# Weight splits in halves beside attention, and both column halves of the last expert's down products ahead of both sends, in a hybrid attention and mixture-of-experts block

### What does this kernel compute?

```python
n = rmsnorm(h, g_mix)                                   # 512 tokens x 1024
z = n @ w_in                                            # all projections of three mixers, and gate logits
y_na  = neighbourhood_attention(q_na, k_na, v_na, rpb)  # 8 heads of 64, window 8 x 16
y_mla = latent_attention(...)                           # 8 heads, low-rank q and kv
y_mem = memory_attention(q_mem, mem, ...)               # 4 heads of 128, 256 memory tokens
merged = g0 * (y_na @ w_o_na) + g1 * (y_mla @ w_o_mla) + g2 * (y_mem @ w_o_mem)
h = h + merged @ w_out
# 16 experts; each takes its best 64 tokens
xs = rmsnorm(h, g_ffn)[idx]
y = (silu(xs @ w_gate[e]) * (xs @ w_up[e])) @ w_down[e]
h = h + scatter_add(y * gain, idx)
return rmsnorm(h, g_final)
```

### What was edited?

In the plan, a split that is woven between attention units is cut into two halves rather than four quarters, again one piece behind each unit. For the last expert, TensorE makes the down products of both column halves before it sends either; before, the second chunk of the second half was made between the two sends. ScalarE now makes `ye2_hi` ahead of its four squares of the first half (before, behind three of them). VectorE makes `ye2_lo` ahead of the four adds of the first half and the four gains (before, behind them all). The two loops over `gain_first_half` name the same four calls in the same order as the one loop before.

```diff
                 if any(later[0] == "unit" for later in steps[n + 1:n + 6]):
-                    queued = [("split", st[1] + 2, q, q + 1) for q in range(QUARTERS)]
+                    queued = [("split", st[1] + 2, q, q + 2) for q in range(0, QUARTERS, 2)]
                 else:
                     ordered.append(("split", st[1] + 2, 0, QUARTERS))
...
-            for t in range(TB - 1):
-                square_half(0, t)
             act.wait_ge(down_mm, N_EXP + 1)
             act.activation(ye2_hi[:], bank[5][:], ACT.Copy, scale=slot_gain[:, N_EXP - 1:N_EXP]).then_inc(y_hi_ready, 1)
-            square_half(0, TB - 1)
+            for t in range(TB):
+                square_half(0, t)
             act.wait_ge(fin_bias, 1)
...
             last_down_half(0, (0, 1))
-            last_down_half(1, (0,))
+            last_down_half(1, (0, 1))
             send_half(0)
-            last_down_half(1, (1,))
             send_half(1)
...
+            dve.wait_ge(y_hi_ready, N_EXP + 1)
+            dve.scalar_tensor_tensor(ye2_lo[:], bank[5][:], slot_gain[:, N_EXP - 1:N_EXP], ye2_hi[:].bitcast(F32),
+                                     ALU.mult, ALU.subtract).then_inc(y_ready, 1)
             for t in range(TB):
                 add_half(0, t)
             dve.wait_ge(fin_g_in, 32)
-            for t in range(TB):
+            for t in range(2):
                 gain_first_half(t)
-            dve.wait_ge(y_hi_ready, N_EXP + 1)
-            dve.scalar_tensor_tensor(ye2_lo[:], bank[5][:], slot_gain[:, N_EXP - 1:N_EXP], ye2_hi[:].bitcast(F32),
-                                     ALU.mult, ALU.subtract).then_inc(y_ready, 1)
+            for t in range(2, TB):
+                gain_first_half(t)
             dve.wait_ge(fin_sq, TB)
             dve.tensor_scalar(stat[:, 44:44 + TB], stat[:, 32:32 + TB], 1.0 / D, EPS, ALU.mult, ALU.add).then_inc(fin_bias, 1)
             add_half(1, 0)
```

### What did one profiled run look like?

How to read it: one execution, slowest core, us unless ns; L and a number is a source line. 1 busy time by engine, 2 the same in 40 slices (tenths; PEclk the granted TensorE clock), 3 DMA queues, 4 the chain that set the end, 5 groups by cost and what they waited for, 6 DMA issues and landing times.

```text
span 1064.3 us, 12462 instructions
## 1 busy us (share of the span) xinstructions
PE 966.9 (91%) x5027; PEld 593.1 (56%) x5027; DVE 432.3 (41%) x763; ACT 315.1 (30%) x589; POOL 38.0 (4%) x30
## 2 busy tenths in 40 slices
PE   5999899997999999999998299999998989899884
PEld 4889677775777888888876133333333333333222
DVE  3632466678773233334522603232332232323224
ACT  4723456655664232334332001010100000100004
POOL 0190000000000000000000000000000000000000
PEclk9999999999999999999999599999999999989998
DMA  9432121112200723232296899999999999999993
GB/s 296 144 107 71 43 78 26 43 57 80 80 2 1 198 81 119 79 107 91 79 403 291 337 379 427 427 427 426 428 427 429 429 427 430 426 429 427 429 424 127
DMA packets 55896, 258.93 MB, mean 243 GB/s; under 512 B 4365, under 2 KB 33450, under 8 KB 43050
## 3 DMA queue, kind: packets, MB, share of 16 engines
q1 hardware_dynamic: 54410, 253.56, 60.3%
q0 software_dynamic: 1152, 4.19, 1.0%
q10 hardware_dynamic: 288, 0.53, 0.2%
HBM read 254.08 MB, written 4.19 MB: 243 GB/s over the span
## 4 chain that ended last, share of the span: by engine, by line
PE 71%; DMA 17%; DVE 6%; ACT 3%; issue 2%; SPq 1%; ACTq 0%; DVEq 0%; POOLq 0%
PE bank L1337 13%; DMA gu_w<-in_w_up 12%; PE bank L1054 11%; PE bank L1056 11%; PE bank L1055 11%; PE bank L1372 8%; DMA down_w<-in_w_down 2%; PE bank L1097 2%; PE bank L1131 2%; PE bank L1088 2%; PE bank L1316 2%; PE bank L1184 1%; PE bank L1185 1%; PE bank L1186 1%; PE bank L1068 1%
## 5 line engine op out<-in xcount | busy, mean ns | idle before, releaser
L1337 PE MATMUL bank<-gu_w,xs_t 128*64 128x512 f32 x1024 | 236.0, 608 | 11.6 <-DMA gu_w<-in_w_gate 10.5
L1337 PEld LDWEIGHTS bank<-gu_w,xs_t 128*64 128x64 f32 x1024 | 71.5, 139 | 159.0 <-issue 139.2
L1434 DVE TENSOR_TENSOR w_lo<-w_raw,w_hi 128x512 fp32r<-128x512 f32 (+4 forms) x77 | 98.3, 1279 | 124.6 <-ACT w_hi L802 124.6
L1054 PE MATMUL bank<-nt_hi,w_hi 128*128 128x512 f32 x336 | 134.9, 401 | 3.7 <-DVE w_lo L1434 3.4
L1056 PE MATMUL bank<-nt_hi,w_lo 128*128 128x512 f32 x336 | 131.3, 391 | 0.0
L1055 PE MATMUL bank<-nt_lo,w_hi 128*128 128x512 f32 x336 | 131.2, 390 | 0.0
L1372 PE MATMUL bank<-down_w,hidden_t 128*64 128x512 f32 x464 | 107.0, 612 | 8.4 <-ACT hidden_t L999 5.9
L1698 DVE TENSOR_TENSOR h_tok<-bank,h_tok 128x512 f32<-128x512 f32 x120 | 74.4, 683 | 25.7 <-PE bank L1316 25.7
L802 ACT ACTIVATE w_hi<-w_raw 128x512 fp32r<-128x512 f32 (+4 forms) x77 | 81.8, 1065 | 9.3 <-PE bank L1186 6.4
L1054 PEld LDWEIGHTS bank<-nt_hi,w_hi 128*128 128x128 f32 x336 | 63.3, 188 | 23.1 <-issue 9.5
L1372 PEld LDWEIGHTS bank<-down_w,hidden_t 128*64 128x64 f32 x464 | 33.1, 140 | 72.2 <-issue 63.5
(11 more groups left out here) (269 smaller groups left out, 1349.9 us busy)
## 6 DMA issues: line engine op xcount, KB each, us to landing
gu_w<-in_w_up SPq DMA_DIRECT2D x32, 2048.0 KB, 30.0
gu_w<-in_w_gate SPq DMA_DIRECT2D x31, 2048.0 KB, 28.7
down_w<-in_w_down SPq DMA_DIRECT2D x29, 2048.0 KB, 21.4
w_raw<-in_w_in SPq DMA_DIRECT2D x22, 1024.0 KB, 5.0
w_raw<-in_w_mem_kv SPq DMA_DIRECT2D x4, 1024.0 KB, 9.2
w_raw<-in_w_out SPq DMA_DIRECT2D x4, 1024.0 KB, 5.0
last_down<-in_w_down_last SPq DMA_DIRECT2D x4, 1024.0 KB, 22.5
x_tok<-in_x SPq DMA_DIRECT2D x4, 512.0 KB, 11.3
```

The lines of the kernel that those rows point to most:

```text
L1054: pe.matmul(ps, l_hi, r_hi, start=(k == 0), stop=False)
L1337: last = pe.matmul(bank[m][CAP * hf:CAP * hf + CAP, :], xs_t[:, 4 * c + k, rows], gu_w[i][2 * m + c][:, k, HALF * hf:HALF * hf + HALF], st ...
L1434: dve.tensor_tensor(w_lo[j % 2][:, part], w_raw[j % 2][:, part], w_hi[j % 2][:, part].bitcast(F32), ALU.subtract).then_inc(w_lo_ready, end ...
```

### How long did it take before?

| | |
|---|---|
| time, median of 3 runs | 1069.94 us (1068.33 to 1070.56) |
| profiled execution, its own time | 1066.1 us |
| its span in the trace | 1064.3 us |
| TensorE matmul busy | 966.9 us (91%) |
| VectorE busy | 432.3 us (41%) |
| ScalarE busy | 315.1 us (30%) |
| HBM read, mean rate | 254.08 MB, 243 GB/s |

### Did it help?

The kernel needs nearly the same time, 0.23% less.

| | before | after |
|---|---|---|
| median, 20 runs of each | 1068.28 us (1065.70 to 1072.00) | 1066.28 us (1063.19 to 1068.33) |
| ratio of after to before | | 0.9977, 95% interval 0.9968 to 0.9986 |
| profiled execution, its own time | 1066.1 us | 1068.27 us |
| its span | 1064.3 us | 1066.3 us |

The changed kernel is faster by 0.23% (0.14 to 0.32%), about 2.4 us. The two profiled executions point the other way by 2.0 us, so stages have to be compared, not spans. Here are the first and last score products of the neighbourhood attention and of the latent attention, in the kernel before and then in the changed one (shortest, median and longest in ns, then the first and last start in us).

A forecast was written before the change was run, and what follows sets the result against it. TensorE was taken to bound attention, and a TensorE-ScalarE-VectorE chain, VectorE fuller, the tail. Halves at nothing and tail +1.2 us on 1069.94 gave about 1071.1, less a little for removed waits: 1070.9 us, range 1068.8 to 1073.2.

The forecast's parts named there:

- the bound on what cutting the splits in halves can remove: Attention stage, 130 to 340 us: halves can remove at most 1.0 us of TensorE waits; valued at nothing.
- A longer operation can hold a softmax step back: Attention: doubled VectorE split operations may delay a softmax step by up to 0.68 us now and then.
- The tail: After the last experts' weight stream: first sends about 1.8 us later, second half's adds near 1052.6 against 1051.41 us; +1.2 us.
- the wait that is saved: Tail: VectorE's idle before the second half's first add, about 0.75 us, gained but less than the later start costs.
- The forecast's sum of VectorE's durations: Tail, VectorE: after the low part (0.75 us), four adds (2.48 us) and four gains (2.49 us) before the second half's adds.

### Why was the prediction wrong?

The prediction was no change, 1070.9 us with a range of 1068.8 to 1073.2 us; the changed kernel took 1066.28 us, and its ratio of 0.9977 (0.9968 to 0.9986) says faster. Of the 4.6 us between forecast and measurement, 1.7 us is the starting point: the three runs that the forecast started from had a median of 1069.94 us, the twenty later ones 1068.28 us. The rest is the change itself, forecast at +1.0 us and measured at -2.0 us between the medians of twenty runs (about -2.4 us by the ratio).

**The main cause.** A weight split makes a tile's high part on ScalarE and then its low part on VectorE, in pieces, one behind each attention unit. With halves the last piece comes earlier in both engines' lists, behind the second unit and ahead of steps that wait for TensorE, and this took away TensorE's waits for low parts at the beginning of the neighbourhood attention. First to last neighbourhood score product went from 99.2 to 95.5 us. With the halves alone and the tail as before, the ratio was 0.9976 (0.9964 to 0.9988) and that stage took 95.4 us.

**The step that failed** was the bound on what cutting the splits in halves can remove, at most 1.0 us of waits, and then its value, set at nothing. The bound was read from a stretch of 130 to 340 us, but the first score product of the stage starts at 104.1 us. From 104 us on the same row of the kernel before has 3.4 us of waits for low parts: the 0.96 us at 131.66 us that the bound held, and 2.49 us at 120.2 us that its window left out. The term was mis-sized by its window.

**What the waits were made of** was not part of the prediction either. It treated a split as so much time of an engine that is not full. The trace of the kernel before shows a place in a list: VectorE idle for 5.52 us in front of a softmax step that waited for TensorE's transposes, with a ready quarter behind it whose high part had been made at 113.79 us and whose low part started at 119.33 us. The Trainium skill, "PSUM — Partial Sum Buffer", section "Engine vs sequencer instructions", states that the queues of ScalarE, VectorE and GpSimdE are strict FIFO. By that rule a ready operation cannot pass one that waits, and the trace agrees: 5.52 us idle with ready work behind. ScalarE's list had its part: the last quarter's high part came behind a copy that waited 2.50 us for TensorE and was done only at 118.24 us, and the 0.96 us wait was one for ScalarE's high part. Quarter operations with two behind each unit, which end as early in the lists as halves do, took 95.5 us in the stage and gave a ratio of 0.9974 (0.9963 to 0.9985), so it is the place and not the size of the operations that gains.

**A longer operation can hold a softmax step back**: named in the prediction as a risk of up to 0.68 us at a time and left out of its sum. It happened, in the latent attention, which went from 59.1 to 60.2 us, and at one place it was more: TensorE stood 1.22 us for a normalisation where it had stood 0.19 us before. The 0.68 us counted only VectorE's longer operation; the half's high part on ScalarE took longer too (1.04 us, a quarter's 0.62 us), and the low part waited 1.26 us for it before its own 1.23 us. With halves only for the splits queued before the memory attention, and the tail as before, the latent stage took 59.3 us. That kernel took 1062.74 us, a ratio of 0.9952 (0.9933 to 0.9970), which is lower than the latent stage alone explains.

**The tail** was right in mechanism and sign: eight more products ahead of the first send start VectorE's chain later, and the wait that is saved (0.75 us ahead of the second half's first add) is smaller. Forecast +1.2 us; the traces have 18.7 us before and 19.7 us after from the last expert's first down product to the last vector step, and the tail part alone gave a ratio of 1.0017 (1.0004 to 1.0030). The forecast's sum of VectorE's durations was a little high: from the start of four adds in a row to the start of what follows it is 2.39 us, where the forecast took their 2.48 us.

**What stays open.** How the 3.4 us divide between VectorE's order and ScalarE's is an estimate from one trace; no run moved the pieces in one list alone. The stages of the two traces sum to about -1.6 us, and the measured ratio says -1.5 to -3.4 us. Some 0.8 us between the sum and the middle of the interval isn't attributed; with one trace of each kernel, the unchanged stretch from the first expert product to the last expert's first down product differs by up to 1.6 us among the six kernels (428.7 to 430.3 us), which is enough to hide it. The granted clock does not explain the gain: over 104 to 204 us its mean was 0.98 in both kernels. In each it stood at the upper level (2.4 GHz) but for one stretch that reached 0.50 (1.2 GHz): between 120 and 126 us in the kernel before, right behind TensorE's 2.49 us wait, and between 158 and 164 us in the changed one, where TensorE had been busy without a gap since 140 us.

### What carries over to other kernels?

When a change moves work within an engine's list, look at what stands directly ahead of the moved work and whether that waits: a short ready operation behind a stalled one waits out the stall with it. Look at every engine that the work passes through, since here the high part on ScalarE came late as well as the low part on VectorE. Read the waits that a change can remove over the whole stage, from its first instruction, and hold them against the row of the whole execution; over the whole execution of the kernel before, TensorE waited 5.5 us for low parts, 3.4 us of it in the attention stages. Consider cutting pieces differently by stage: here halves ended waits at the start of the neighbourhood attention and held back a step in the latent attention.

### What did the runs show that was not expected?

The start of the kernel, the same instructions in all six kernels, took between 103.3 and 107.8 us to the first neighbourhood score product. That spread is larger than the whole effect of the change, and it made the changed kernel's traced execution the longer one (1066.3 us against 1064.3 us) although its median is lower.
